# Reordering the work of ScalarE and VectorE around attention in a hybrid decoder layer

## The diff under test

In each iteration: on ScalarE `high_dv` goes ahead of `high_u(1)`, and `high_k` and `keep_k` go ahead of `low_o(2)` and `high_p(3)`. On VectorE `differ_v` goes ahead of `conv(1)`, `low_v` ahead of the scores, the split of Q0 ahead of `lru_tail(1)`; `low_p(2)` and `add_o(1)` go behind `softmax_b(3)` and `turn_k`, in exchanged order; `low_k` and `turn_q` go ahead of `low_p(3)`, in exchanged order. In the prologue the split of the first XL0 goes behind `high_k` and `low_k`. No work is added or removed.

```diff
@@ -831,8 +831,8 @@
             nc.scalar.activation(prm[:, C_T2, :], prm[:, C_T0, :], ACT.Ln).then_inc(prm_act, 1)
 
             exp_table()
+            high_k(-1)
             split_w(-1, NG + XL0)
-            high_k(-1)
             take_q(-1, 0)
             keep_k(-1, 0)
             split_w(-1, NG + XL1)
@@ -962,12 +962,12 @@
                 lru_in(1)
                 if split:
                     split_w(n, GA1)
+                high_dv(n)
                 high_u(1)
                 gate_l(0)
                 take_gates(0)
                 s_copy(0)
                 s_copy(1)
-                high_dv(n)
                 first_decay(0)
                 decays(0)
                 if split:
@@ -1021,15 +1021,14 @@
                 if last:
                     proj.high_w(act, 6)
                 if not last:
+                    high_k(n)
                     take_q(n, 0)
+                    keep_k(n, following)
                 low_o(2)
                 high_p(3)
-                if not last:
-                    high_k(n)
                 if split_next:
                     split_w(n, NG + XL1)
                 if not last:
-                    keep_k(n, following)
                     high_q(n, 0)
                     take_q(n, 1)
                 low_o(3)
@@ -1195,8 +1194,6 @@
             done(nc.vector.tensor_scalar(col(C_T0), col(C_T1), 1.0, None, ALU.add))
             turn_k(-1, 0)
             add_k(-1)
-            dve.wait_ge(*w_low.at(-1, NG))
-            split_w(-1, NG + XL0)
             dve.wait_ge(prm_act, 2)
             done(nc.vector.tensor_scalar(col(C_POS4SP), col(C_T0), 1.0, None, ALU.is_equal))
             done(nc.vector.tensor_scalar(col(C_T0), col(C_T0), -1.0, None, ALU.add))
@@ -1212,6 +1209,8 @@
             done(nc.vector.tensor_scalar(col(C_BR), col(C_BR), 0.5, None, ALU.mult))
             done(nc.vector.tensor_scalar(col(C_BI), col(C_BI), 0.5, None, ALU.mult))
             low_k(-1)
+            dve.wait_ge(*w_low.at(-1, NG))
+            split_w(-1, NG + XL0)
             turn_q(-1, 0)
             dve.wait_ge(consts_in, N_CONST * 16)
             nc.vector.tensor_scalar(prev_mask[:, :, :], cap[:, 0, :].unsqueeze(1).broadcast_to([P, GQ, BLK]),
@@ -1367,12 +1366,13 @@
                     proj.low_y(dve, 0, 0)
                 elif q == NQUART - 1 and g > 1:
                     proj.low_w(dve, 2 * g - 4)
+                differ_v(n)
                 conv(1)
                 low_u(1)
                 silu_l(0)
                 if split:
                     split_w(n, GA0)
-                differ_v(n)
+                low_v(n, g)
                 if split:
                     split_w(n, GA1)
                 select(0)
@@ -1381,7 +1381,6 @@
                 top(1)
                 if q < NQUART - 1:
                     norm_x(n)
-                low_v(n, g)
                 input_x(0)
                 if split:
                     split_w(n, GL1)
@@ -1409,10 +1408,10 @@
                 top(3)
                 add_o(0)
                 low_p(1)
+                if split_next:
+                    split_w(n, Q0)
                 lru_tail(1)
                 softmax_b(2)
-                if split_next:
-                    split_w(n, Q0)
                 if last:
 
                     silu_l(1)
@@ -1426,8 +1425,6 @@
                     silu_l(1)
                     lru_gate(1)
                     gate_o(0)
-                add_o(1)
-                low_p(2)
                 softmax_b(3)
                 if split_next:
                     split_w(n, Q1)
@@ -1437,19 +1434,21 @@
                     turn_k(n, following)
                 if last:
                     proj.low_w(dve, 5)
+                low_p(2)
+                add_o(1)
                 gate_o(1)
                 if not last:
                     add_k(n)
                 if split_next:
                     split_w(n, NG + XL0)
+                if not last:
+                    low_k(n)
+                    turn_q(n, 0)
                 if last:
                     proj.low_w(dve, 6)
                 low_p(3)
                 add_o(2)
                 gate_o(2)
-                if not last:
-                    turn_q(n, 0)
-                    low_k(n)
                 if split_next:
                     split_w(n, NG + XL1)
                 if not last:
```

## The computation

```python
h = rmsnorm(x, ln_gain[l])
z = jnp.einsum('bsd,de->bse', h, w_in[l])
q, k, v, g_attn, x_lru, g_lru = jnp.split(z, SPLITS, axis=-1)
q = partial_rope(q.reshape(b, s, N_Q_HEADS, HEAD_DIM), cos, sin)
k = partial_rope(k.reshape(b, s, N_KV_HEADS, HEAD_DIM), cos, sin)
v = v.reshape(b, s, N_KV_HEADS, HEAD_DIM)
y_attn = swa_sink_attention(q, k, v, sinks[l])
y_attn = rmsnorm(y_attn * jax.nn.silu(g_attn), attn_out_gain[l])
u = causal_depthwise_conv(x_lru, conv_w[l], conv_b[l])
y_lru = rg_lru(u, w_rgate[l], b_rgate[l], w_igate[l], b_igate[l], lru_lambda[l])
y_lru = rmsnorm(y_lru * jax.nn.silu(g_lru), lru_out_gain[l])
y = jnp.einsum('bse,ed->bsd', jnp.concatenate([y_attn, y_lru], axis=-1), w_out[l])
x = x + y
```

## Where the time went without the edit

| what | value |
|---|---|
| time, median of 3 runs | 1384.62 us (1384.24 to 1387.7) |
| profiled execution, its own time | 1387.7 us |
| its span | 1386.1 us |
| TensorE matmuls busy | 1356.8 us, 98% |
| VectorE busy | 968.2 us, 70% |
| ScalarE busy | 845.1 us, 61% |
| granted TensorE clock, mean | 0.996 of full speed |
| waits of TensorE, 0 to 56 us | 6.5 us |
| waits of TensorE, 56 to 300 us | 10.3 us: `gl` 4.3, `w_lo` 3.8, `o_sb` 2.2 |
| waits of TensorE, 300 to 980 us | none |
| waits of TensorE, 980 to 1100 us | 5.5 us, of which `p_lo` 2.7 |
| VectorE's split of one weight group | 1.22 us |

### Its profile

How to read it: one execution, slowest core, us unless ns; L and a number is a source line. 1 busy time by engine, 2 the same in 40 slices (tenths; PEclk the granted TensorE clock), 3 DMA queues, 4 the chain that set the end, 5 groups by cost and what they waited for, 6 DMA issues and landing times.

```text
span 1386.1 us, 22291 instructions
## 1 busy us (share of the span) xinstructions
PE 1356.8 (98%) x6756; PEld 1108.7 (80%) x6756; DVE 968.2 (70%) x1663; ACT 845.1 (61%) x1728; POOL 226.8 (16%) x251
## 2 busy tenths in 40 slices
PE   8999999999999999999999999999989999999998
PEld 7777777788888888888888888888867888888886
DVE  5888888887787868778687868778686534444442
ACT  7878787868586776858677675857765322213120
POOL 2030303021221303121130312113030000000000
PEclk9999999999999999999999999999999999999999
DMA  9766666664645455454546565454626423233220
GB/s 322 251 222 247 220 240 233 241 211 161 214 149 202 160 209 186 177 198 161 185 170 213 170 252 194 152 187 171 213 94 195 152 76 106 87 95 107 75 91 31
DMA packets 98289, 243.22 MB, mean 175 GB/s; under 512 B 8112, under 2 KB 43056, under 8 KB 98224
## 3 DMA queue, kind: packets, MB, share of 16 engines
q1 hardware_dynamic: 91200, 217.79, 46.2%
q0 software_dynamic: 7024, 24.65, 4.5%
HBM read 179.49 MB, written 62.91 MB: 175 GB/s over the span
## 4 chain that ended last, share of the span: by engine, by line
PE 84%; DVE 6%; issue 4%; ACT 3%; DMA 2%; POOL 1%; SPq 0%; DVEq 0%; ACTq 0%; POOLq 0%
PE ring L1510 48%; PE acc_b L204 12%; PE ring L204 11%; PE ps_tv L1573 4%; PE ps_s L1549 3%; PE ps_tv L1560 2%; PE ring L1587 1%; DVE cu L1311 1%; DVE w_lo L1056 1%; PE ring L1597 1%; POOL rope L655 1%; PE ps_tv L1549 1%; DMA rows<-x_d 1%; DMA ri<-x_d 1%; DVE ya L1294 0%
## 5 line engine op out<-in xcount | busy, mean ns | idle before, releaser
L1510 PE MATMUL ring<-split,w_hi 128*128 128x512 f32 x2288 | 719.6, 396 | 6.0 <-DVE w_lo L1056 4.1
L1510 PEld LDWEIGHTS ring<-split,w_hi 128*128 128x128 f32 x2288 | 422.6, 189 | 103.8 <-issue 6.5
L1510 PE MATMUL ring<-split,w_lo 128*128 128x512 f32 x1144 | 447.8, 391 | 0.0
L1510 PEld LDWEIGHTS ring<-split,w_lo 128*128 128x128 f32 x1144 | 215.4, 188 | 46.2
L644 POOL TENSOR_SCALAR_AFFINE_SELECT p_hi_c<-p_hi 128x512 fp32r<-128x512 f32 x64 | 42.1, 659 | 528.3 <-ACT p_hi L872 528.2
L864 ACT ACTIVATE p_sb<-s_sb,smax 128x129 f32<-128x129 f32 x256 | 99.6, 391 | 0.6
L1800 ACT ACTIVATE w_hi<-res 128x1024 fp32r<-128x1024 f32 x15 | 15.9, 1059 | 134.4 <-DVE res L1870 134.4
L1311 DVE SCALAR_TENSOR_TENSOR cu<-xl,prm,cu 128x512 f32<-128x512 f32 x96 | 72.1, 751 | 29.2 <-ACT cu L891 24.3
L204 PE MATMUL ring<-split,y_own 128*128 128x512 f32 x384 | 91.2, 392 | 0.0
L204 PE MATMUL acc_b<-wo_rest,y_own 128*128 128x512 f32 x384 | 89.8, 390 | 1.1 <-DVE wo_rest L165 1.1
L204 PEld LDWEIGHTS acc_b<-wo_rest,y_own 128*128 128x128 f32 x384 | 71.9, 188 | 16.5 <-DVE wo_rest L165 1.6
(11 more groups left out here) (246 smaller groups left out, 2428.6 us busy)
## 6 DMA issues: line engine op xcount, KB each, us to landing
w_hi<-w_split_scratch SPq DMA_DIRECT2D x108, 512.0 KB, 3.3
w_lo<-w_split_scratch SPq DMA_DIRECT2D x108, 512.0 KB, 4.3
w_raw<-w_tiles_d SPq DMA_DIRECT2D x36, 512.0 KB, 4.3
w_split_scratch<-w_hi SPq DMA_DIRECT2D x36, 512.0 KB, 4.9
w_split_scratch<-w_lo SPq DMA_DIRECT2D x36, 512.0 KB, 5.7
y_scratch<-hs POOLq DMA_DIRECT2D x32, 256.0 KB, 6.3
y_scratch<-ya POOLq DMA_DIRECT2D x16, 512.0 KB, 6.2
rows<-y_scratch SPq DMA_DIRECT2D x8, 1024.0 KB, 7.6
```

What stands on the lines that cost most here:

```text
L1510: last = mm(bank(r), w[:, i % WSLOTS, k, :], h[:, par, k, :], start=(k == 0 and j == 0), stop=(k == KC - 1 and j == 2))
```

## A guess before measuring

TensorE, busy 98% of the span, was taken to bound the kernel. 9 us lost in twelve iterations and about 4 in three with splits, against some 3 regained, gave +10 us: 1394 us, range 1383 to 1403.

## Measured

Slower: a run takes 1.4% more time than it did.

The changed kernel takes 1404.34 us in the median against 1384.84 us for the kernel before, a ratio of 1.0138 (95% interval 1.012 to 1.0155): slower by 19.5 us. The profiled execution of before is one of its longer ones (1387.7 us), that of the changed kernel one of its shorter (1403.35 us), so their spans differ by 15.6 us only; what follows is read mainly from single iterations, which do not hang on that.

The account below looks back on a forecast made before the run.

Parts of the forecast that it names:

- Slower, through this chain: Last attention block: keep_k, waiting for low_k, delays high_p(3) and low_p(3), so the product starts late; slower by over 0.3%: 0.62.
- the small copy behind `keep_k`: ScalarE, last attention block: an estimated 0.25 us after keep_k's 0.74, both done at about 480.0.
- Late by 0.75 us in each of twelve iterations, 9 us: Last block's product, iterations without splits: low_p(3) ends about 482.0, product some 0.75 us late, 9 us over twelve.
- 4 us lost in the iterations that split weights: Three iterations with splits: a 1.2 us split ahead of turn_k and low_p(2) may lose 1 to 2 us each, about 4.
- 3 us regained in the early waits: First four iterations, waits on VectorE of about 10 us: some 3 us regained there and by smoother iteration starts.
- The other side: Earlier rotation of k ends add_k about 1 us sooner, chain fits, early waits halve: 1379 us; faster by over 0.3%: 0.14.

## Looking back

### Why the prediction was right in its direction and wrong in its size

**The main cause.** Moving the k chain (`high_k`, `keep_k`, `low_k`, `turn_q`) ahead of the last block's `low_o(2)`, `high_p(3)` and `low_p(3)` makes that block's product with v, `weigh_v(3)`, start late in each of the twelve iterations that split no weights for the next one (the fourth to the fifteenth, the steady ones). With the k chain alone put back, the changed kernel took 1383.19 us instead of 1404.34; with the k chain alone moved in the kernel before, it took 1411.36 us. Within the chain it is `keep_k` that does most of it: with `keep_k` alone put behind `high_p(3)`, the kernel took 1386.56 us.

**Slower, through this chain: right.** The prediction held that steady iterations could not gain, since TensorE waited for nothing there, and that they would lose through `keep_k`, which waits for VectorE's `low_k` and holds up `high_p(3)` behind it. The trace after shows that sequence, link for link. Measured against the product of block 2, `low_p(3)` ends at 7.21 us (482.93 less 475.72) where the forecast had 7.6 us (482.0 less 474.40); in it the small copy behind `keep_k`, put at 0.25 us without a row, took 0.31 us. ScalarE takes the next instruction of its list only when the one ahead has had its turn: `high_p(3)` had its input when the transposes ended, near 477.2, and began at 481.61, behind `keep_k`. The Trainium skill, in PSUM — Partial Sum Buffer, section "Engine vs sequencer instructions", calls the queues of ScalarE and VectorE strict FIFO; these rows of ScalarE agree.

**Late by 0.75 us in each of twelve iterations, 9 us: the step that failed.** The twelve iterations were right, but the 0.75 us was half of what eight of them lost, 1.49 us each. It was mis-sized in two ways.

- The product waits for a second instruction. Its list of needs has `add_o(2)` beside `low_p(3)`, and VectorE runs `add_o(2)` behind it, 0.86 us long. Against the product's due time, `low_p(3)` ended 0.37 us late, half of the forecast, and `add_o(2)` 1.26 us late (483.82, due at 475.72 + 6.84 = 482.56). With these two exchanged, the kernel took 1397.9 us, 6.4 us less. The forecast ended its sum one instruction too soon.
- A wait costs more than the list shows. TensorE's matmuls overlap: one of 0.39 us follows the last after 0.23 us. The listed wait of 1.24 us starts at the modelled end of the matmul before; the product started 1.63 us after that one's start instead of 0.23 (1.40 us lost), and its own successor came after 0.31 us instead of 0.23 (0.08 more). That is 1.48 us. The Trainium skill, in TensorE: Matmul & The Clock Gate, section "Step-by-step: what each phase is for", says that the drain of one matmul overlaps the fill of the next; the 0.39 us rows that start 0.23 us apart agree.

The length of the iterations says the same. These are the first transposes of v at the end of the fourth, the twelfth and the fifteenth iteration (before, then after):

```profile
298.04 0.60 PE L1522 MATMUL ring<-ident,rope 128*128 128x128 f32 x4
...
789.03 0.60 PE L1522 MATMUL ring<-ident,rope 128*128 128x128 f32 x4
...
971.40 0.60 PE L1522 MATMUL ring<-ident,rope 128*128 128x128 f32 x4
```

```profile
296.38 0.60 PE L1521 MATMUL ring<-ident,rope 128*128 128x128 f32 x4
...
799.31 0.60 PE L1521 MATMUL ring<-ident,rope 128*128 128x128 f32 x4
...
985.22 0.60 PE L1521 MATMUL ring<-ident,rope 128*128 128x128 f32 x4
```

The first eight of these iterations took 490.99 us before and 502.93 us after, 61.37 and 62.87 us each: 1.49 us more in each. The three of the last quarter, whose listed wait is about 0.97 us, took 182.37 and 185.91 us: 1.18 us more in each. The eleven lose 15.5 us, as much as the two profiled spans differ by (15.6 us); the twelfth is counted with the first four below, and what else was gained and lost about cancels.

With `keep_k` alone put back behind `high_p(3)` no wait is listed in these iterations, and still the eight took 493.03 us, 0.26 us more each than in the kernel before:

```profile
292.09 0.60 PE L1522 MATMUL ring<-ident,rope 128*128 128x128 f32 x4
...
785.12 0.60 PE L1522 MATMUL ring<-ident,rope 128*128 128x128 f32 x4
```

That is 2.0 of the 3.4 us which that kernel takes over the one with the whole chain put back (1386.56 and 1383.19 us).

Against the kernel with the whole chain put back, the twelve steady iterations of the changed kernel took 17.0 us more (752.29 and 735.27 us), where the forecast had 9 us for them, and the three that split weights 4.1 us more. The two profiled spans differ by 20.2 us.

**4 us lost in the iterations that split weights, 3 us regained in the early waits: a small sum, but the parts wrong.** These iterations do show new waits of 2.1 us each ahead of a product with v, more than the 0.7 us before, and the waits on `gl` and `w_lo` fell by 6.3 us. The first four iterations together came out 1.4 us shorter than before (265.49 against 266.88 us), where the forecast had 1 us more. But the two are largely one thing. With the k chain put back, putting `low_p(2)` and `add_o(1)` back as well left the time where it was (1383.69 against 1383.19 us): it moved the waits back to `gl` and `w_lo`, raised TensorE's listed waits between 56 and 300 us from 9.2 to 11.6 us, and lessened the wait in the last iteration from 4.6 to 2.7 us. All the moves besides the k chain brought 1.9 us together (ratio 0.9989, 0.9979 to 0.9999); which of them was not isolated.

**The last iteration: left out of the sum.** Its wait ahead of a product grew from 2.7 to 4.6 us, through the later `low_p(2)` and `add_o(1)`: with these put back as well it was 2.7 us again.

**The other side, an `add_k` that ends 1 us sooner and lets the chain fit: wrong.** Measured from the product of block 2, it ended after 1.76 us, against 2.00 us before (476.40 less 474.40), so 0.24 us sooner. The shuffle of `turn_k` did come 1.76 us sooner (3.07 us ahead of that product instead of 1.31), but GpSimd's sine product, which stands behind the mask of block 2 as the prediction said, started 0.41 us ahead of it where it had been 0.51 us.

### What to carry to other kernels

When work is put ahead of an instruction in an in-order list, add up the whole chain to the consumer, and end the sum at the last of all the consumer's waits, not at the one that the move touches first; here the second wait was 0.86 us behind. An instruction that waits for another engine, like `keep_k`, belongs behind whatever the bottleneck engine needs next, even if it is short: 1.05 us with its copy here, and its place was worth 17.8 us. Where a second engine is nearly full, a wait that shrinks beside one that grew is no gain until a run puts the one back and shows whether the other returns.

### What the runs showed of the hardware

A wait of TensorE between overlapping 128x512 matmuls cost 1.49 us of an iteration where 1.24 us was listed (eight iterations, 502.93 against 490.99 us), and 0.26 us where nothing was listed (493.03 us).

After some of the longer waits the granted clock of TensorE fell. In the changed kernel, after the wait of 4.60 us in the last iteration, it stood at half, the 1.2 GHz level, and came back to full, 1.00 from 1047.5 us on (time window, then busy us and instructions of each engine, granted clock, share and GB/s of DMA):

```profile
1041.90:1044.50 2.60, 2.60 (x9) 2.11 (x9) 1.51 (x2) 0.52 (x1) 0.00 (x0) 0.50 0.45 158
1044.50:1047.50 3.00, 3.00 (x14) 2.50 (x13) 1.93 (x4) 0.68 (x2) 1.81 (x4) 0.92 0.46 164
```

At half clock the matmuls took 0.63 us each instead of 0.39. Of the three waits of 2.1 us in that kernel, the first two were followed by half clock (0.50 from 89.3 to 91.0 us, 0.51 from 157.5 to 159.0 us) and the third was not (1.00 from 223.6 to 227.0 us). With the k chain alone moved in the kernel before, each of the three waits of 4.0 us was followed by half clock (0.50 from 98.4, 166.9 and 235.6 us on), so a part of that kernel's loss may be the clock's. After the 1.24 us wait of the steady iteration the clock stayed at 1.00 (484 to 486 us), so the steady loss owes nothing to it.
